# Moving one weight split to GpSimd and unpairing the first two units of a feed-forward stage

## The diff under test

The first two gu units are no longer run as a pair: TensorE runs the high products of gu0, its low products, and then gu1 like every other gu unit. The remainder of unit 0 is made by GpSimd, in two halves, ahead of its sums of squares, and is told by a new signal `first_split`. The matmul that sums the squares moves from the middle of gu2 to the end of gu1. ScalarE and VectorE lose the special order of units 0 and 1: the root and the reciprocal become part of gu0's turn, and VectorE's order after the token tiles is now remainder 1, remainder 2, then for gu0 add, reciprocal, scale, product; for gu1 add, scale, remainder 3, product; and so on.

```diff
-        for n, u in enumerate(units):
-            S.free(u, w_split.at(n + 1))
+        S.free(units[0], first_split.at(2))
+        for n, u in enumerate(units[1:], 1):
+            S.free(u, w_split.at(n))
...
# tensor
-                for b in range(2):
-                    for k0 in range(0, KT, 4):
-                        for a in range(2):
-                            pe.wait_ge(*w_high.at(2 * b + a + 1))
-                            for k in range(k0, k0 + 4):
-                                if b == 0:
-                                    pe.wait_ge(*x_split.at(k + 1))
-                                by_high(b, b, a, k)
-                for b in range(2):
-                    pe.wait_ge(*w_split.at(b + 1))
-                    for a in range(2):
-                        for k in range(KT):
-                            mm = by_low(b, b, a, k)
-                    mm.then_inc(*unit_done.one())
+                for k0 in range(0, KT, 4):
+                    for a in range(2):
+                        pe.wait_ge(*w_high.at(a + 1))
+                        for k in range(k0, k0 + 4):
+                            pe.wait_ge(*x_split.at(k + 1))
+                            by_high(0, 0, a, k)
+                for a in range(2):
+                    pe.wait_ge(*first_split.at(a + 1))
+                    for k in range(KT):
+                        mm = by_low(0, 0, a, k)
+                return mm
 
             def gate_up(b, n):
 
-                pe.wait_ge(*added.at(b - 1))
-                pe.wait_ge(*w_split.at(n + 1))
+                if b >= 2:
+                    pe.wait_ge(*added.at(b - 1))
+                pe.wait_ge(*w_split.at(n))
...
-                    if n == 2 and a == 0:
-                        pe.wait_ge(*summed.at(3))
-                        nc.tensor.matmul(total, K.con(C_ONE), sq[:, 0], start=True, stop=True).then_inc(*totalled.one())
...
+                if what == "gu":
+                    (gate_up(i, n) if n else gate_up_first()).then_inc(*unit_done.one())
+                    if n == 1:
+                        pe.wait_ge(*summed.at(3))
+                        nc.tensor.matmul(total, K.con(C_ONE), sq[:, 0], start=True, stop=True).then_inc(*totalled.one())
                     continue
...
# scalar
-            copy_low(0)
-            round_unit(3)
-            copy_low(1)
-            round_unit(4)
-            act.wait_ge(*totalled.at(1))
-            nc.scalar.activation(K.rs[:, 0, 0:SEQ], total, ACT.Sqrt, bias=K.eps[:, 0:1], scale=1.0 / D).then_inc(*rooted.one())
-            silu(0)
-            silu(1)
             for n, (what, i) in enumerate(FF_ORDER):
-                if n < 2:
-                    continue
                 if what == "gu":
-                    copy_low(i)
+                    act.wait_ge(*unit_done.at(n + 1))
+                    if i:
+                        act.wait_ge(*added.at(i))
+                    nc.scalar.copy(part_low[:], pair_of(i)[:, :, SEQ:]).then_inc(*low_copied.one())
                 if n + 3 <= last:
                     round_unit(n + 3)
                 if what == "gu":
-                    silu(i)
+                    if i == 0:
+                        act.wait_ge(*totalled.at(1))
+                        nc.scalar.activation(K.rs[:, 0, 0:SEQ], total, ACT.Sqrt, bias=K.eps[:, 0:1], scale=1.0 / D).then_inc(*rooted.one())
+                    act.wait_ge(*scaled.at(i + 1))
+                    nc.scalar.activation(sil[:, i % 2], z[:, i % 2, 0], ACT.Silu).then_inc(*silu_made.one())
...
# gpsimd
+            for part in range(2):
+                pool.wait_ge(*w_high.at(part + 1))
+                at = slice(part * half_unit, (part + 1) * half_unit)
+                nc.gpsimd.tensor_tensor(low[:, 0, at], S.buf(units[0])[:, at], high[:, 0, at], ALU.subtract).then_inc(*first_split.one())
             pool.wait_ge(*squared.at(2))
...
# vector
-            def add(b):
+            def scale(b):
                 dve.wait_ge(*low_copied.at(b + 1))
                 nc.vector.tensor_tensor(z[:, b % 2], pair_of(b)[:, :, 0:SEQ], part_low[:], ALU.add).then_inc(*added.one())
-
-            def scale(b):
+                if b == 0:
+                    dve.wait_ge(*rooted.at(1))
+                    link(dve, K.dve_step, nc.vector.reciprocal(rs, K.rs[:, 0, 0:SEQ]))
                 dve.wait_ge(*added.at(b + 1))
...
-            remainder(0)
             remainder(1)
             remainder(2)
-            add(0)
-            remainder(3)
-            add(1)
-            dve.wait_ge(*rooted.at(1))
-            link(dve, K.dve_step, nc.vector.reciprocal(rs, K.rs[:, 0, 0:SEQ]))
-            scale(0)
-            scale(1)
-            remainder(4)
-            times(0)
-            times(1)
             for n, (what, i) in enumerate(FF_ORDER):
-                if n < 2:
-                    continue
                 if what == "gu":
-                    add(i)
                     scale(i)
-                if 3 <= n <= last - 2:
+                if 1 <= n <= last - 2:
                     remainder(n + 2)
                 if what == "gu":
                     times(i)
```

More of the change, by code:

```diff
@@ L1873, in ffn @@
         totalled, rooted = K.sig("summed"), K.sig("rooted")
-        w_high, w_split, unit_done = K.sig("w_high"), K.sig("w_split"), K.sig("unit_done")
+        w_high, w_split, first_split, unit_done = K.sig("w_high"), K.sig("w_split"), K.sig("first_split"), K.sig("unit_done")
         low_copied, added, scaled, silu_made, product, hid_high, hid_made = (
@@ L1944, in _ @@
             entry.tensor(pe)
-            gate_up_first()
             for n, (what, i) in enumerate(FF_ORDER[0:last]):
-                if n < 2:
+                if what == "gu":
[3 more added lines that the diff above has]
+                        nc.tensor.matmul(total, K.con(C_ONE), sq[:, 0], start=True, stop=True).then_inc(*totalled.one())
                     continue
-                if what == "gu":
-                    gate_up(i, n)
-                    continue
-                pe.wait_ge(*w_split.at(n + 1))
+                pe.wait_ge(*w_split.at(n))
                 pe.wait_ge(*hid_made.at(2 * i + 2))
@@ L1963, in _ @@
                     if t == 0:
-                        pe.wait_ge(*w_split.at(last + 1))
+                        pe.wait_ge(*w_split.at(last))
                         pe.wait_ge(*hid_made.at(2 * i + 4))
@@ L1992, in _ @@
                 last_square.then_inc(*squared.one())
[L1993 to L2001, removed]
-            round_unit(2)
-            copy_low(0)
-            round_unit(3)
-            copy_low(1)
-            round_unit(4)
-            act.wait_ge(*totalled.at(1))
-            nc.scalar.activation(K.rs[:, 0, 0:SEQ], total, ACT.Sqrt, bias=K.eps[:, 0:1], scale=1.0 / D).then_inc(*rooted.one())
-            silu(0)
-            silu(1)
+            round_unit(2)
             for n, (what, i) in enumerate(FF_ORDER):
-                if n < 2:
-                    continue
                 if what == "gu":
-                    copy_low(i)
+                    act.wait_ge(*unit_done.at(n + 1))
+                    if i:
+                        act.wait_ge(*added.at(i))
+                    nc.scalar.copy(part_low[:], pair_of(i)[:, :, SEQ:]).then_inc(*low_copied.one())
                 if n + 3 <= last:
@@ L2039, in remainder @@
             def remainder(n):
-                dve.wait_ge(*w_high.at(n + 3 if n else 2))
+                dve.wait_ge(*w_high.at(n + 3))
                 s = n % parts
                 nc.vector.tensor_tensor(low[:, s], S.buf(units[n]), high[:, s], ALU.subtract).then_inc(*w_split.one())
-            def add(b):
+            def scale(b):
                 dve.wait_ge(*low_copied.at(b + 1))
                 nc.vector.tensor_tensor(z[:, b % 2], pair_of(b)[:, :, 0:SEQ], part_low[:], ALU.add).then_inc(*added.one())
-            def scale(b):
+                if b == 0:
+                    dve.wait_ge(*rooted.at(1))
+                    link(dve, K.dve_step, nc.vector.reciprocal(rs, K.rs[:, 0, 0:SEQ]))
                 dve.wait_ge(*added.at(b + 1))
```

## The computation

```python
def rmsnorm_2(x, g, eps=NORM_EPS):
    xf = x.astype(jnp.float32)
    y = xf * lax.rsqrt(jnp.mean(xf * xf, -1, keepdims=True) + eps)
    return (y * g.astype(jnp.float32)).astype(x.dtype)

def swiglu(x, w_gate, w_up, w_down):
    return (jax.nn.silu(x @ w_gate) * (x @ w_up)) @ w_down

# in second_block, for each of the two layers
hdn = swiglu(rmsnorm_2(x, ng[0]), ffn1_w_gate[layer], ffn1_w_up[layer], ffn1_w_down[layer])
x = x + 0.5 * rmsnorm_2(hdn, ng[1])
...
hdn = swiglu(rmsnorm_2(x, ng[4]), ffn2_w_gate[layer], ffn2_w_up[layer], ffn2_w_down[layer])
x = x + 0.5 * rmsnorm_2(hdn, ng[5])
```

## Baseline

| what | value |
|---|---|
| time, median of 3 (lowest to highest) | 2033.29 us (2028.87 to 2034.32) |
| profiled execution, its own time | 2034.32 us |
| its span | 2032.5 us |
| mean granted TensorE clock | 0.919 of full speed |
| TensorE matmul busy | 1856.8 us (91%) |
| VectorE busy | 1059.1 us (52%) |
| ScalarE busy | 630.2 us (31%) |
| GpSimd busy | 48.7 us (2%), 26 instructions |
| low parts of weights on VectorE (L2043) | 132 of 128x2048, mean 2387 ns |
| add of the two halves of a gu unit on VectorE (L2047) | 88, mean 691 ns |

### One profiled run, no edit

One profiled execution on the slowest core, in us unless ns is written; L12 is line 12 of the kernel. 1 busy time (PEld: TensorE's weight loads), 2 busy tenths in 40 slices (PEclk: granted clock), 3 DMA queues, 4 the chain that ended last, 5 costly groups with the idle time before them and its releaser, 6 DMA issues. The chain is left out here.

```text
span 2032.5 us, 30616 instructions
## 1 busy us (share of the span) xinstructions
PE 1856.8 (91%) x13044; PEld 1386.1 (68%) x13044; DVE 1059.1 (52%) x1908; ACT 630.2 (31%) x971; POOL 48.7 (2%) x26
## 2 busy tenths in 40 slices
PE   6999989889999799989997799999998988769998
PEld 5544446575444288878886678878886777557887
DVE  4122233342222386662268586668666664558666
ACT  3000012240000244431133464445444502036443
POOL 0000000000000020000000010001000000011000
PEclk9799889887889899999897899999999999679999
DMA  9799971346999955514430345545542312034540
GB/s 367 287 425 424 425 302 45 130 165 272 425 425 425 379 193 189 190 66 145 166 104 1 124 166 186 186 145 192 191 170 103 126 60 86 4 145 160 191 168 21
DMA packets 58193, 405.32 MB, mean 199 GB/s; under 512 B 6416, under 2 KB 7824, under 8 KB 10432
## 3 DMA queue, kind: packets, MB, share of 16 engines
q1 hardware_dynamic: 58048, 403.25, 51.4%
HBM read 402.17 MB, written 1.05 MB: 198 GB/s over the span
## 5 line engine op out<-in xcount | busy, mean ns | idle before, releaser
L1896 PE MATMUL ps<-ffn_x,ffn_wh 128*128 128x512 f32 x1408 | 498.6, 408 | 17.7 <-DVE ffn_x L2036 8.5
L1899 PE MATMUL ps<-ffn_x,ffn_wl 128*128 128x256 f32 x1408 | 375.1, 281 | 0.0
L1896 PEld LDWEIGHTS ps<-ffn_x,ffn_wh 128*128 128x128 f32 x1408 | 270.5, 192 | 92.4 <-issue 14.6
L2043 DVE TENSOR_TENSOR ffn_wl<-w,ffn_wh 128x2048 fp32r<-128x2048 f32 x132 | 314.5, 2387 | 1.2
L1899 PEld LDWEIGHTS ps<-ffn_x,ffn_wl 128*128 128x128 f32 x1408 | 257.6, 189 | 1.5
L1978 ACT CAST ffn_wh<-w 128x2048 fp32r<-128x2048 f32 (+1 forms) x140 | 252.7, 1805 | 1.4 <-PEq L2480 0.7
L1997 ACT COPY ffn_part_low<-ps 128x512 f32<-128x512 f32 x88 | 51.5, 586 | 345.4 <-PE ps L1899 342.6
L2047 DVE TENSOR_TENSOR ffn_z<-ps,ffn_part_low 128x512 f32<-128x512 f32 x88 | 60.8, 691 | 163.4 <-ACT ffn_part_low L1997 163.1
L1940 PE MATMUL ps<-ffn_wh,ffn_hidh 128*128 128x512 f32 x352 | 138.2, 393 | 0.0
L1942 PE MATMUL ps<-ffn_wh,ffn_hidl 128*128 128x512 f32 x352 | 137.5, 391 | 0.0
L1941 PE MATMUL ps<-ffn_wl,ffn_hidh 128*128 128x512 f32 x352 | 137.2, 390 | 0.0
(11 more groups left out here) (510 smaller groups left out, 2746.9 us busy)
## 6 DMA issues: line engine op xcount, KB each, us to landing
w<-in_ffn_gu SPq DMA_DIRECT2D x88, 1024.0 KB, 4.8
w<-in_moe_gu SPq DMA_DIRECT2D x78, 1024.0 KB, 16.5
w_extra<-in_moe_gu SPq DMA_DIRECT2D x50, 1024.0 KB, 21.2
w<-in_ffn_dn SPq DMA_DIRECT2D x44, 1024.0 KB, 4.8
w_extra<-in_moe_dn SPq DMA_DIRECT2D x32, 1024.0 KB, 17.6
w<-in_moe_dn SPq DMA_DIRECT2D x32, 1024.0 KB, 21.8
w<-in_ab_xbc SPq DMA_DIRECT2D x6, 1024.0 KB, 4.9
w<-in_ab_out SPq DMA_DIRECT2D x6, 1024.0 KB, 5.2
```

The costliest lines, as they stand in the source:

```text
L1896: return nc.tensor.matmul(pair_of(b)[:, a], high[:, s, tile(a, k)], X[:, k], start=k == 0, stop=False)
L1899: return nc.tensor.matmul(pair_of(b)[:, a, 0:SEQ], low[:, s, tile(a, k)], XH[:, k], start=False, stop=k == KT - 1)
L2043: nc.vector.tensor_tensor(low[:, s], S.buf(units[n]), high[:, s], ALU.subtract).then_inc(*w_split.one())
```

## Forecast, written ahead of the run

The prediction took TensorE, twice waiting for VectorE, to bound each feed-forward opening. Waits 0.6 us plus GpSimd's blocking 2 us make 2.6 us a stage, 10 us over four stages: 2043 us, range 2034 to 2050.

## On the chip

Slower: a run takes 1.1% more time than it did.

The changed kernel takes 2051.43 us (median of 4, 2049.87 to 2059.26) against 2033.23 us before. The ratio, 1.0113 with a 95% interval of 1.0092 to 1.0134, takes in 21 executions of the changed kernel (median 2054.36 us, 2049.87 to 2062.08) and stands for 23 us. So the kernel is slower by 18 us in the medians and by 23 us by the ratio, about twice the 10 us that were forecast, and its time lies just outside the range. The ratios compare undisturbed executions alone; one execution of the kernel in which GpSimd writes zeros took 3475.17 us and is left out.

The account below looks back on a forecast made before the run.

Parts of the forecast that it names:

- TensorE's two old waits for VectorE, 1.30 and 1.14 us, go: Feed-forward openings: one remainder less on VectorE shortens its queue, so both TensorE waits, 2.4 us a stage, should go.
- A new wait of about 3 us takes their place: Ahead of the fourth unit: 9.0 us until its remainder, TensorE covers about 6.0, so about 3 us replaces 2.4 us.
- GpSimd's subtraction falls into the token phase and blocks VectorE: Token phase: two half subtractions block VectorE up to 3.6 us; updates reading PSUM may pass, so 2 us a stage.
- Nothing after the opening gives the time back: Rest of each feed-forward stage: TensorE runs without waits after the opening, so lost time is not recovered.
- The rival that was named: Openings: updates and idle gaps absorb GpSimd's work, new wait half as long; each stage gains 1 us, 2029 us; faster 0.10.

## Afterwards

### Why the prediction had the direction and missed the size

The change made the kernel slower: 2051.4 us against 2033.2 us in the medians, a ratio of 1.0113, where 10 us were forecast. The openings of the four feed-forward stages, where the change acts, grew by 22 us. Two causes share this, and each was shown by taking it away. First, GpSimd's subtraction holds up VectorE in the token phase, the stretch in which VectorE updates and splits the eight token tiles that TensorE waits for: 3.3 us a stage. Second, TensorE now waits 2.87 us ahead of the fourth gate-and-up unit and comes out of it at half its clock: 2.1 us a stage. With GpSimd writing zeros at the same place instead of subtracting, the ratio to the kernel before fell to 1.0046. With the fourth unit's remainder made early, ahead of the reciprocal, it fell to 1.0040, and with both it was 0.9987.

- **TensorE's two old waits for VectorE, 1.30 and 1.14 us, go: right.** Neither is in the changed kernel's trace.
- **A new wait of about 3 us takes their place: right.** The chain from the matmul of the squares to the fourth unit's remainder is 9.0 us long, as forecast, and TensorE waits 2.87 to 2.88 us in all four stages. By TensorE's idle times the exchange of waits cost 0.56 us a stage; 0.6 was forecast. About 0.4 us of it came back elsewhere in the opening, so that it shows as 0.15 us net.
- **GpSimd's subtraction falls into the token phase and blocks VectorE: right in kind, wrong in size.** The forecast took 2 us of at most 3.6, on the ground that the token updates, which read PSUM, may pass. In three of the four stages they do pass: an update takes 0.47 us beside GpSimd. But VectorE ran splits and updates in turn, and an update that could have passed still came behind the split ahead of it (a split of 2.08 us from 1175.54 on, the update at 1177.55, the next split at 1177.94), so that passing hardly helped. The two splits took 2.08 and 2.17 us instead of 0.48. In the first stage, where the update has two inputs from SBUF, one update took 1.71 us and one split 2.42 us. The term is 3.3 us, 13 us over four stages where 8 were forecast. With GpSimd writing the same tile without reading, a split inside the write took 0.48 us, and the token phase was back at 7.4 us.
- **The step that was left out: the clock.** The forecast priced the new wait as time and nothing more. But TensorE came out of the wait of 2.87 us at a granted clock of 0.50, while in the kernel before it came out of 1.30 us at 1.00. The unit behind the wait took 7.05 to 8.43 us instead of 5.66, 2.1 us more on average and 8 us over the four stages. With that unit's remainder made ahead of the reciprocal, the wait was gone and the stretch behind it ran at 1.00. Two waits of 2.44 us in sum and one of 2.87 us are almost the same waiting time, and not the same cost.
- **Nothing after the opening gives the time back: right.** Within a few us the times follow the four openings in all five kernels that were measured against the kernel before. The changed kernel's openings grew by 22.2 us and its time by 23 us by the ratio. With zeros it was 9.2 and 9.4 us, with the early remainder 9.8 and 8.1, with both -3.4 and -2.6, and with the subtraction alone put into the kernel before 6.7 and 4.9.

What the sum should have been: 3.3 for the token phase, 2.1 for the clock and 0.15 net for the waits, 5.55 us a stage, 22 us. The rival that was named, all of GpSimd's work absorbed and the new wait halved, did not happen. Only with both costs taken out did each opening become 0.9 us shorter than before, and the time, at 2033.2 us, could not be told from the 2035.6 us of the kernel before in the same runs.

The Trainium skill states the rule for the first cause (SBUF — State Buffer, "Who interferes with whom"): "A DVE instruction with two SBUF inputs contends with a GpSimd instruction that reads SBUF, not with one that only writes it" (DVE is VectorE). This case agrees on each side of it: a split took 2.08 and 2.17 us beside the subtraction and 0.48 us beside the write, and the update with one SBUF input took 0.47 us. For its size, the Trainium skill (GPSIMD Engine Reference, "Elementwise — side-by-side cycle accounting") gives 4497 ns for an add of two tiles of 2048 float32 on GpSimd, so by estimate 2.25 us for half of it. The trace has 2.34 and 2.51 us for the two half subtractions of the first stage.

One thing stays open. The profiled execution of the changed kernel was 25.7 us of span longer than that of before, 3.5 us more than its four openings. These 3.5 us lie outside the feed-forward openings and were not traced to a cause. They are less than the 12 us by which executions of the changed kernel differ among themselves (2049.87 to 2062.08 us).

### What to carry to other kernels

Work given to an idle engine is priced by what it blocks on the busy one, at the time that it runs: here a subtraction that takes VectorE 2.3 us undisturbed made VectorE's token phase 3.3 us longer from GpSimd, because it stood in the way of the splits that TensorE was waiting for. Moved alone, with the old order kept, it cost a net 1.7 us a stage. When short waits are merged into one, look up the granted clock behind each wait in the trace: in this kernel one wait of 2.87 us cost 2.1 us more than its own length, while behind one of 1.30 us the clock was full. And when a long chain (root, reciprocal, SiLU) is put into an engine's fixed order, first place ahead of it what the bottleneck engine needs next and what doesn't depend on the chain: with one remainder moved ahead of that chain, each opening became 3.1 us shorter.

### What the runs showed of the hardware that was not expected

- After a wait of 2.87 to 2.88 us the unit behind it took 7.0 to 8.4 us instead of 5.66 in all eight cases (four stages each with the subtraction and with zeros), and the granted clock was 0.50 to 0.56 over the first 1.4 to 2.0 us behind the wait. Behind the waits of 0.68 to 1.41 us of the kernel before it was 1.00, as it was behind the longest wait of the kernel with the early remainder, 1.51 us.
- How long the half clock lasts differs: in the second stage of the changed kernel the fourth unit took 7.12 us, in the first 8.43 us, behind the same wait.
- GpSimd is held up as well as holding up: its three sums of squares took 6.58 us with one whole VectorE remainder beside them, and about 8.5 us with two.
